# Score products of the recurrent heads, levels four to seven: the keys in use and the queries of odd blocks alone

### What is the reference?

```python
b = jnp.cumsum(gc, axis=1)
diff = b[:, :, None] - b[:, None, :]
decay = jnp.exp(jnp.where(causal, diff, NEG_INF))
scores = jnp.einsum('bthd,bshd,btshd->bhts', qc, kc, decay)
o = (jnp.einsum('bhts,bshv->bthv', scores, vc)
     + jnp.einsum('bthd,bhdv->bthv', qc * jnp.exp(b), S))
```

### Which lines change?

For levels four to seven the stationary operand of each score product (the keys) is cut to the first 128 - 2^(l-1) positions of the chunk: 120, 112, 96 and 64 columns in place of 128. The moving operand is cut to the odd blocks, 64 queries in place of 128, read and written with a stride. `pick` reads and writes as many partitions as there are keys. The number of products, the order of the work, the waits and levels one to three stay.

```diff
--- before.py
+++ after.py
@@ -1742,6 +1742,16 @@
 
             return ap[:, 0:width].rearrange("p (n f t) -> p n f t", f=2, t=1 << (l - 1))[:, :, half]
 
+        FEW_KEYS = 4
+
+        def keys_of(l):
+
+            return P - (1 << (l - 1)) if l >= FEW_KEYS else P
+
+        def late(ap, l):
+
+            return ap.rearrange("p (n f t) -> p n f t", f=2, t=1 << (l - 1))[:, :, 1]
+
         def span(l):
 
             return T if l in SAMPLE_LEVELS else SEQ
@@ -1811,7 +1821,10 @@
                 steps.wait(pe, name, h)
                 for c in range(NC):
                     cols = slice(c * P, (c + 1) * P)
-                    mm = pe.matmul(chunk_out(PAIR_OF[l], c), x_[:, cols], y_[:, cols], start=True, stop=True)
+                    out, keys, queries = chunk_out(PAIR_OF[l], c), x_[:, cols], y_[:, cols]
+                    if l >= FEW_KEYS:
+                        out, keys, queries = late(out[0:keys_of(l)], l), keys[:, 0:keys_of(l)], late(queries, l)
+                    mm = pe.matmul(out, keys, queries, start=True, stop=True)
                 if l in SAMPLE_LEVELS:
                     if l > 1:
                         hv.wait(pe, f"pick_s{l - 1}", h)
@@ -1898,8 +1911,9 @@
                     return ap.rearrange("p c (n f t) -> p c n f t", f=2, t=half)[:, :, :, 1] if l > 1 else ap
 
                 hv.wait_last(dve, h)
-                out, m = right(att[:, 0:NC]), right(bc(masks[:, l], 1, NC))
-                src = right(chunks_of(PAIR_OF[l]))
+                kn = keys_of(l)
+                out, m = right(att[0:kn, 0:NC]), right(bc(masks[0:kn, l], 1, NC))
+                src = right(chunks_of(PAIR_OF[l])[0:kn])
                 dve.sem_inc(pick_turn, 1)
                 hv.done(dve.copy_predicated(out, m, src), f"pick{l}")
                 if l in SAMPLE_LEVELS:
```

### Where does the old version spend its time?

How to read it: one execution, slowest core, us unless ns; L and a number is a source line. 1 busy time by engine, 2 the same in 40 slices (tenths; PEclk the granted TensorE clock), 3 DMA queues, 4 the chain that set the end, 5 groups by cost and what they waited for, 6 DMA issues and landing times.

```text
span 2758.0 us, 40225 instructions
## 1 busy us (share of the span) xinstructions
PE 2650.9 (96%) x16397; PEld 2531.7 (92%) x16397; DVE 1276.3 (46%) x1480; ACT 649.9 (24%) x957; POOL 995.2 (36%) x413
## 2 busy tenths in 40 slices
PE   8998999999999999999999999958999999999997
PEld 6976599999999999999999999958999999999997
DVE  4986636322222223275666667663542222222226
ACT  4013714110001000153434334441320001000102
POOL 2543352576667666500000000002334444444442
PEclk9999999999999999999999999979999999999998
DMA  4342032233333333323122111202111111111111
GB/s 146 105 90 67 1 110 93 100 138 122 129 137 137 122 129 122 122 90 115 67 74 72 61 63 70 85 24 88 45 39 46 46 38 53 46 46 38 53 46 71
DMA packets 89285, 223.78 MB, mean 81 GB/s; under 512 B 23031, under 2 KB 38584, under 8 KB 89016
## 3 DMA queue, kind: packets, MB, share of 16 engines
q1 hardware_dynamic: 69600, 178.56, 19.1%
q10 hardware_dynamic: 19576, 43.65, 4.4%
HBM read 163.41 MB, written 58.74 MB: 81 GB/s over the span
## 4 chain that ended last, share of the span: by engine, by line
PE 84%; DVE 10%; ACT 3%; issue 2%; POOL 1%; DMA 0%; DVEq 0%; ACTq 0%; SPq 0%; POOLq 0%
PE ps L343 50%; PE ps L1760 7%; PE ps L352 7%; PE ps L1814 4%; PE ps L423 3%; PE ps L456 3%; PE ps L470 2%; DVE lev L1881 2%; ACT lev L2007 2%; PE ps L1094 1%; DVE ck L1881 1%; DVE raw L1881 1%; PE ps L1855 1%; DVE prod L884 1%; PE ps L1431 1%
## 5 line engine op out<-in xcount | busy, mean ns | idle before, releaser
L259 POOL TENSOR_TENSOR w_hi<-w_raw,ones 128x1024 fp32r<-128x1024 f32 x148 | 363.1, 2453 | 1593.3 <-PE ps L343 663.6
L343 PE MATMUL ps<-a_hi,w_hi 128*128 128x352 f32 x1896 | 612.9, 323 | 7.9 <-POOL w_lo L261 4.6
L343 PE MATMUL ps<-a_hi,w_lo 128*128 128x352 f32 x1896 | 610.1, 322 | 0.0
L343 PE MATMUL ps<-a_lo,w_hi 128*128 128x352 f32 x1896 | 608.5, 321 | 0.0
L261 POOL TENSOR_TENSOR w_lo<-w_raw,w_hi 128x1024 fp32r<-128x1024 f32 x148 | 377.4, 2550 | 11.6
L343 PEld LDWEIGHTS ps<-a_hi,w_hi 128*128 128x128 f32 x1896 | 355.7, 188 | 10.1 <-DVE q_t L999 4.2
L343 PEld LDWEIGHTS ps<-a_lo,w_hi 128*128 128x128 f32 x1896 | 357.8, 189 | 0.0
L343 PEld LDWEIGHTS ps<-a_hi,w_lo 128*128 128x128 f32 x1896 | 356.0, 188 | 0.0
L716 ACT ACTIVATE sq<-ssq 128x1056 f32<-128x1056 f32 x64 | 69.7, 1089 | 1214.7 <-DVE ssq L681 1214.7
L343 PE MATMUL ps<-h_hi,w_hi 128*128 128x352 f32 x1056 | 342.4, 324 | 0.1
L343 PE MATMUL ps<-h_hi,w_lo 128*128 128x352 f32 x1056 | 339.9, 322 | 0.0
(11 more groups left out here) (301 smaller groups left out, 4281.3 us busy)
## 6 DMA issues: line engine op xcount, KB each, us to landing
w_raw<-w SPq DMA_DIRECT2D x156, 512.0 KB, 3.4
p_raw<-w SPq DMA_DIRECT2D x32, 512.0 KB, 4.3
w_hi_scratch<-p_hi SPq DMA_DIRECT2D x32, 512.0 KB, 2.7
w_lo_scratch<-p_lo SPq DMA_DIRECT2D x32, 512.0 KB, 3.6
w_hi<-w_hi_scratch SPq DMA_DIRECT2D x32, 512.0 KB, 4.0
w_lo<-w_lo_scratch SPq DMA_DIRECT2D x32, 512.0 KB, 4.9
x_scratch<-x ACTq DMA_DIRECT2D x16, 528.0 KB, 3.1
x<-x_scratch ACTq DMA_DIRECT2D x16, 528.0 KB, 7.9
```

Source lines behind the costliest of these rows:

```text
L259: pool.tensor_tensor(hi, whole, bc(ones[:, 0:P], 1, KC), ALU.mult).then_inc(hi_made, 1)
L343: mm = pe.matmul(tiles[:, t], wt[:, b, w], at_[:, k, cols], start=(n == 0 and i == 0), stop=(n == len(ks) - 1 and i == 2))
```

### How long did it take before?

| | |
|---|---|
| time, median of 3 runs | 2762.04 us |
| the profiled execution's own time | 2759.89 us |
| its span | 2758.0 us |
| PE busy over the span | 2650.9 us (96%) |
| DVE, ACT, POOL busy over the span | 46%, 24%, 36% |
| PE busy from 1380 to 1460 us, within the heads | 78.42 of 80 us, granted clock 1.00 |
| DVE and ACT busy in the same stretch | 54.95 and 32.61 us |
| PE busy from 1780 to 1880 us, the last head | 68.95 of 100 us, granted clock 0.81 |

### What was expected?

PE was taken to bound the heads, paced by weight loads; narrower keys save 0.11, 0.22, 0.45 and 0.90 us, 1.7 us a head, 13.4 us for eight, of which 10 to 11 stay: 2751 us, range 2744 to 2762 us.

### What happened to the run time?

Change in run time: -0.55%.

The time after is 2751.76 us, the median of seven runs (2741.58 to 2753.46), against 2762.04 us for seven runs of the kernel before. The ratio is 0.9945 with a 95% interval from 0.9927 to 0.9963: faster by 0.4 to 0.7%. The profiled execution took 2752.91 us.

A forecast was written before the change was run, and what follows sets the result against it.

The forecast's parts named there:

- PE bounds the heads, and what it saves reaches the end: In the heads PE is busy 78.42 of 80 us; projection follows level seven without a gap, so savings lie on the path.
- Halving the queries brings nothing by itself: In the score products the weight load sets the 0.11 us a record, so moving fewer queries alone gains nothing.
- Only the narrower keys bring anything: At levels four to seven only loading fewer key columns shortens records: 1.7 us a head, 13.4 us for eight heads.
- A column of the load is worth 0.88 ns: Weight loads of 32 columns take 112 ns against 196 for 128, so levels four to seven save 7 to 56 ns a record.
- Some is lost to a fixed cost at the narrow end and to the last head, and 10 to 11 us stay of 13.4: Each narrow record's fixed cost and the last head, PE busy only 69 of 100 us, leave about 10 to 11 us.
- The picks bring nothing: The picks cover as many elements on each partition as before, so DVE gains nothing.
- The strided operands and odd key counts could make records slower: Levels four to seven: 0.02 us more on each of 512 records, 10 us, time 2772 us; slower by over 0.5%: chance 0.05.

The follow-up runs named there:

- second series: Follow-up on one chip: full change again, queries alone, keys alone and level seven alone, beside 31 runs of the kernel before (median 2759.87 us); full change 2747.65 us.

### Why was the prediction right, and which step in it was not?

The kernel takes 2751.76 us after the change and 2762.04 us before; 2751 us was predicted. A second series gave 2747.65 against 2759.87 us. **The main cause:** PE is the bound in the heads, and the products of levels four to seven hold it for less time because both their operands became narrower. From the first load of a level to the next line's first load, they took 1.78, 1.83, 1.78 and 1.83 us before and take 1.63, 1.63, 1.35 and 1.08 us after. The distance from one head to the next, at full clock (less what the lowered clock cost), fell by 1.54 us, from 75.22 to 73.68 us: about 1.35 us behind level seven on PE, and 0.18 us more at the first product with the state, whose wait for DVE shrank because DVE works on from the end of level seven. With what the lowered clock cost taken off every execution, the full change takes 2686.0 us against 2698.4, 12.3 us less, which is eight times 1.54 us.

That the forecast came within 1 us is in part luck. Single executions of the kernel after lie between 2741.58 and 2753.46 us, and the 95% interval of the ratio leaves room for 10 to 20 us of gain; it spans the border at 0.5%, beyond which the forecast gave a chance of 0.26. One step of the working was wrong, too, and the sum held only because the change cut the queries as well, which that step held to be worth nothing.

- *PE bounds the heads, and what it saves reaches the end.* Right in the main. What the levels save reaches the next head, and the wait for DVE ahead of level six, which was said to move with level five, moved with it (PE is ahead by 0.36 us behind level five and by 0.41 at the start of level six). Overlooked was the wait for DVE's `state` behind level seven, which gave 0.18 us. In the last head, where the vector chain leads, the stretch from level one to level seven did not shrink (36.64 us before, 36.74 after, 38.24 in a second profile of the change), as was assumed when something was taken off for it.
- *Halving the queries brings nothing by itself.* Right. With the queries halved and all 128 keys kept, level seven took 1.83 us as before, and the kernel 2764.63 us (ratio 1.0015, 1.0003 to 1.0028). The lowered clock accounts for the small loss: with what it cost taken off, the time is 2698.0 us against 2698.4.
- *Only the narrower keys bring anything.* Wrong; this is the step that failed. With the keys cut to 120, 112, 96 and 64 and all 128 queries moved, level seven's loads took 137 ns each on average but 16 of them were still spread over 1.72 us (at all four levels one load started 109 ns after the other, whatever the number of keys), and the kernel took 2762.93 us (ratio 1.0008, 0.9993 to 1.0023). The step rested on 16 products that move 4 columns under loads of 128 and take as long as the score products. That shows that the load is a limit at 0.11 us; it does not show that moving 128 columns is a lower one. The row that would have told was there: products of 512 moved columns in the kernel before, with loads of 128 columns too, had their third and fourth load 0.43 us apart (1413.52 and 1413.95 us), which is 0.11 us for 128 moved columns. A record here goes at the slower of its two sides, and both stood at the same pace. The sum came out right because the change narrowed both sides, and the keys, of which 64 to 120 stay, remained at least as wide as the 64 queries.
- *A column of the load is worth 0.88 ns.* Right. With 64 queries moved, loads of 128, 120, 112, 96 and 64 keys start 112, 105, 98, 85 and 58 ns apart (the first with the queries cut alone), 0.84 to 0.88 ns for each key taken away. The Trainium skill, page "TensorE: Matmul & The Clock Gate", section "LDWEIGHTS (loading the stationary operand)", gives the load as its columns divided by 1.2, in ns, which is 0.83 ns a column; this trace agrees within a tenth.
- *Some is lost to a fixed cost at the narrow end and to the last head, and 10 to 11 us stay of 13.4.* About right in size, but how much would be lost was not worked out. The four levels were put at 0.11, 0.22, 0.45 and 0.90 us; their own times fell by 0.15, 0.20, 0.43 and 0.75. A loss at the narrow end is there, but once for level seven and not in each record: PE gains only 0.51 us of the 0.75, since the first load of 64 keys starts 0.22 us late and the projection behind it late as well. The shorter wait for DVE gave most of that back. The medians moved by 10.3 us in the first series and 12.2 in the second. Whether the last head gave less than the others can't be told: seven times 1.54 us and 0.75 us for its level seven are 11.5 us, eight times 1.54 are 12.3, and the 12.3 us measured at full clock are known to about 2.5 us.
- *The picks bring nothing.* Right: over 64 partitions a pick took 729 ns, against a median of 736 before, and with the keys cut alone, which narrows the picks as well, the kernel gained nothing.
- *The strided operands and odd key counts could make records slower.* Not seen: 16 records of 120 keys and 64 queries take less than 16 of 128 and 128 (1.63 against 1.78 us), and with strided queries and all 128 keys level seven took 1.83 us as before.

The two profiled executions differ by 7.0 us only. The part ahead of the heads, which the change doesn't touch, lasted 1293.59 us before and 1296.70 us after, and the lowered clock cost more in it after (18.8 against 13.7 us by the same sum).

### What carries over to other kernels?

The stream of small products went at the slower of weight load and moved columns. Where both stand at the same pace, as they did here at 128 and 128, cutting one of them gives nothing, and cutting both gives the smaller of the two cuts; look for a row that varies each side alone before the gain is put down to one of them. What a level of short products takes can't be read from the durations of single records, which overlap; the distance from its first load to the first load of what follows tells it, but leaves out a late start of the first load. Matching the records behind it between both kernels shows what arrives. And where the lowered clock moves a time by more than the change does, take each execution's granted clock into account: with the change made at level seven alone, this turned a gain of 3 us by the medians into the expected 6.

### What did the runs show of the hardware that was not expected?

The granted clock falls within a PE that is never idle. Windows of the kernel before and of the kernel after, second head, from the products of the sample states on (columns: stretch, length, busy us of PE, PEld, DVE, ACT, POOL, granted clock, DMA share, GB/s):

```profile
1414.00:1422.00 8.00, 8.00 (x42) 6.61 (x41) 3.56 (x5) 2.19 (x3) 0.00 (x0) 1.00 0.18 68
```

```profile
1414.00:1422.00 8.00, 8.00 (x27) 6.69 (x26) 3.12 (x4) 1.09 (x1) 0.00 (x0) 0.57 0.17 68
```

After the change PE ran much of that stretch at half the clock (0.5, the level of 1.2 GHz). The fall came 3.2 us after the start of 16 records that move only 4 columns each; before, the same records were followed by the full clock in this head, and by the half clock in others. In the first seven heads of all six profiles, the first fall of a head, where there was one, came 2 to 5 us after the start of these records. A fall costs a head 1.7 or 3.4 us, more than the whole change gives it. Heads one to six lost 10.2 us in the profile of before, 11.9 and 12.0 us with the full change, 20.5 us with the queries alone, 15.4 with the keys alone and 17.1 with level seven alone. In the four profiles with fewer queries moved every one of these heads lost at least 1.7 us; in the two with all queries three of twelve lost nothing. That would fit with fewer moved columns making the falls more frequent, but the executions of the second series don't bear it out as a rule: the clock cost the full change 61.3 us on average, as much as the kernel before (61.7). With the queries alone it cost 66.3 us, 4.6 us more (give or take 3.6), which by this estimate is the whole of the 0.15% by which that kernel was slower. Why one of the two kernels with half the queries loses more and the other doesn't stays open.

With 64 keys a gap of 0.22 us stands before the first load of level seven ("issue"), with the full change, with the keys alone and with level seven alone; with 128 keys and 64 queries it is absent. The cost shows with the keys alone: matched record by record with the kernel before, that kernel is 0.15 us ahead just before level seven and 0.15 us behind just after it, 0.30 us lost at 64 keys and 128 queries. Loads of 96 keys show no such gap. What causes it stays open.
